# Turning probability blocks with a diagonal of reciprocals, and a reordered entry into the second attention

## What was changed

- `turn` calls a plain matmul with the block of unweighted exponentials as one operand and a 128x128 diagonal of reciprocals as the other, in place of a transpose by the identity. This holds for both attentions.
- `weigh` on POOL writes that diagonal (the identity times the column of reciprocals, 128x128, four places in the tile `bsb`) in place of multiplying up to 1024 columns of exponentials. In `attend1` it waits for the last use of `bsb`.
- In `attend2` the norm of the last state-space group runs before and in the first steps of the loop, among the products of `ga` 7, and `load_ys` is spread over 16 steps behind the values of head 1.
- The fillers have another pattern over the steps (`fills`).
- POOL makes the low parts of the `bs` weights in quarters of 256 columns, over four steps.
- The first two tiles of gated heads are split in the last steps of `attend2`, with other buffers for them; three of their loads are issued early in place of five.

```diff
+    def diag(self, g):
+        return self.bsb[:, 128 * (g % 4):128 * (g % 4) + 128]
...
 def fills(s):
-    if s < 6:
-        return (3, 4, 3, 2, 2, 1, 1, 0)[s + 2]
-    return 1 if 16 <= s < 128 else 0
+    if s < 16:
+        return 2 if s < 5 else 0
+    return (0, 1, 1, 1, 1, 2, 1, 1)[s % 8] if s < 126 else (0, 2, 2, 0)[s - 126]
...
             for j in js:
                 o = bk * 512 + (j - js[0]) * 128
-                t = self.op.transpose(K.ps[2][:, o:o + 128], K.w(p)[:, j * 128:(j + 1) * 128],
-                                      K.c_id)
+                t = self.op.matmul(K.ps[2][:, o:o + 128], K.w(p)[:, j * 128:(j + 1) * 128],
+                                   K.diag(g), start=True, stop=True)
             t.then_inc(*self.done("turn", A, g, half))
...
         self.run(self.late)
         self.fillers = [by_halves(("ga", 7), x, "gatanh")]
+        self.fill(2)
+        for _ in range(5):
+            next(self.side)
         for s in range(-2, 130):
+            if s == -1:
+                for _ in self.side:
+                    pass
...
+    def low_by_quarters(self, i, u):
+        K = self.K
+        for q in range(4):
+            a, b, r = (o + 256 * q for o in (u * 2048, u * 2048 + 1024, i % 3 * 1024))
+            self.wait_ge(*K.at("whi", i))
+            self.op.tensor_tensor(K.hl[:, b:b + 256], K.raw[:, r:r + 256],
+                                  K.hl[:, a:a + 256].bitcast(F32),
+                                  ALU.subtract).then_inc(*self.done("wlo", i))
+            yield
...
-    def weigh(self, A, g, qt, p, causal):
+    def weigh(self, A, g):
         K = self.K
-        nk = (qt + 1) * 128 if causal else 1024
         rd = K.st[:, 4 * (g % 16) + 2:4 * (g % 16) + 3]
-        pw = K.w(p)[:, 0:nk]
+        if A == 1:
+            for m in range(4):
+                self.wait_ge(*K.at("zbias", m))
         self.wait_ge(*K.at("rd", A, g))
-        self.op.tensor_scalar(pw, pw, rd, 0.0, ALU.mult,
+        self.op.tensor_scalar(K.diag(g), K.c_id, rd, 0.0, ALU.mult,
                               ALU.add).then_inc(*self.done("weighed", A, g))
...
-            if s in (2, 4):
-                self.low_y(3, (s // 2 - 1,))
+                self.weigh(2, s + 2)
+            if s in (-2, -1):
+                self.low_y(3, (s + 2,))
+            if s % 16 in (6, 7, 8, 9) or -1 <= s < 3:
+                next(self.quarters, None)
+            if s in (127, 129):
+                self.heads_low(s // 2 - 63)
...
         for s in range(-2, 130):
-            if s == 2:
+            if s == 0:
                 self.heads(1, "qk")
                 for _ in self.side:
                     pass
                 self.heads(1, "fcum")
+            if s == 4:
+                self.fetch(("ga", 7))
                 self.wait_ge(*K.at("gate2", 7, 0))
                 self.wait_ge(*K.at("gate2", 7, 1))
                 self.op.dma_start(d["ga"][7], w(7)
                                   ).then_inc(*self.lands("gate_out1", "stored_ga", 7))
-                for h in (0, 1):
-                    self.load_ys(h)
                 self.heads(1, "v")
+            if 5 <= s < 21:
+                self.load_ys((s - 5) % 8, (s - 5) // 8)
```

More of the change, by code:

```diff
@@ L515 @@
 GS2 = 18
-YA_LOW = (0, 2, 3, 6, 14, 1) + YA
-YA_HIGH = (4, 5, 15, 10, 11, 12, 13, 7)
+YA_LOW = (0, 3, 6, 1, 4, 5) + YA
+YA_HIGH = (2, 14, 15, 10, 11, 12, 13, 7)
 YT = (18, 19, 20, 21, 16, 17, 12, 13)
@@ L1289, in attend2 @@
                 self.fillers = [by_halves(("bs", 7), ys, "m1")]
[L1290 to L1295, removed]
+            self.fill(fills(s))
             if 0 <= s < 128:
                 self.turn(2, s, 7 - s % 8, PROB[s % 3], True)
-            if s == 1:
-                for _ in self.side:
-                    pass
         self.flush()
@@ L2159, in attend2, with heads_high @@
                 self.soft(2, s + 2, 7 - (s + 2) % 8, PROB[(s + 2) % 3], True)
[L2160 to L2163, removed]
+            if s == -2:
+                for _ in self.side:
+                    pass
+            if s in (126, 128):
+                self.heads_high(s // 2 - 63)
+    def heads_high(self, n):
+        K = self.K
+        if n < 6:
+            self.wait_ge(*K.at("ya_in", n))
+        else:
+            self.wait_ge(*K.at("ya", n))
+        if n == 0:
+            self.wait_ge(*K.at("scores", 2, 119))
+        elif n == 1:
+            self.wait_ge(*K.at("top", 2, 119))
+        elif n == 2:
+            self.wait_ge(*K.at("product", 2, 63))
+            self.wait_ge(*K.at("top", 2, 127))
+        for h in (0, 1):
+            self.high(K.w(YA_LOW[n]), K.wrr(YA_HIGH[n]), h, "ya", n, h)
     def last(self):
@@ L2168, in last @@
         self.fetch(("ba", 0), 1)
[L2169 to L2176, removed]
-            for h in (0, 1):
-                self.high(w(YA_LOW[n]), K.wrr(YA_HIGH[n]), h, "ya", n, h)
+        for n in range(2, 8):
+            self.heads_high(n)
         self.fetch(("ba", 1), 1)
@@ L3205, in attend2 @@
                 self.back(2, g, g // 8, 7 - g % 8, w(YA[g // 16 % 2]))
-            if s == -1:
-                next(self.side)
+            if s == -2:
+                for _ in self.side:
+                    pass
             if s > 2 and s % 16 == 2:
@@ L3216, in attend2, with heads_low @@
                 self.fillers = [weighted(7, 23)]
-            self.fill(4 if s >= 126 else fills(s) if s >= 16 else 0)
+            if s >= 16:
+                self.fill(fills(s))
             if 0 <= s < 128:
                 self.turn(2, s, 7 - s % 8, pt2(K, (s // 2) % 2), True)
[L3220 to L3223, removed]
+            if s in (127, 129):
+                self.heads_low(s // 2 - 63)
+        self.fill(4)
+    def heads_low(self, n):
+        self.low(self.K.w(YA_LOW[n]), self.K.wrr(YA_HIGH[n]), self.K.wrr(YA_LOW[n]), 0, "ya", n, 0)
     def gated_heads(self, p, tile):
@@ L3236, in last @@
         self.fetch(("ba", 0), 1)
-        for n in range(8):
-            x = YA_LOW[n]
-            self.low(w(x), K.wrr(YA_HIGH[n]), K.wrr(x), 0, "ya", n, 0)
+        for n in range(2, 8):
+            self.heads_low(n)
+            if n == 3:
+                self.flush()
         self.fetch(("ba", 1), 1)
@@ L3323, in __init__ @@
         super().__init__(K, "pool", op)
+        self.by_quarters = False
+        self.quarters = steps(0)
+    def low_by_quarters(self, i, u):
+        K = self.K
+        for q in range(4):
[5 more added lines that the diff above has]
+            yield
     def weight(self, i, u):
@@ L3329, in weight @@
         hi = K.hl[:, u * 2048:u * 2048 + 1024]
+        if self.by_quarters:
+            self.run(self.quarters)
+            self.quarters = self.low_by_quarters(i, u)
+            return
         self.wait_ge(*K.at("whi", i))
@@ L3425, in attend1 @@
             if s + 2 < 64:
-                self.weigh(1, s + 2, (s + 2) % 8, 18 + (s + 2) % 4, False)
+                self.weigh(1, s + 2)
             if s in (8, 9, 12, 13, 16, 17):
@@ L3601, in attend2 @@
         self.fetch(("za", 7))
+        self.by_quarters = True
         self.fillers = [gate(7)]
         self.mask(0, 7)
+        self.fill(2)
         for s in range(-2, 130):
@@ L3612, in attend2, with heads_low @@
             if s + 2 < 128:
-                self.weigh(2, s + 2, 7 - (s + 2) % 8, PROB[(s + 2) % 3], True)
-            if s in (2, 4):
-                self.low_y(3, (s // 2 - 1,))
+                self.weigh(2, s + 2)
[3 more added lines that the diff above has]
+                next(self.quarters, None)
+            if s in (127, 129):
+                self.heads_low(s // 2 - 63)
+        self.run(self.quarters)
+        self.by_quarters = False
+    def heads_low(self, n):
+        self.low(self.K.w(YA_LOW[n]), self.K.wrr(YA_HIGH[n]), self.K.wrr(YA_LOW[n]), 1, "ya", n, 1)
     def last(self):
@@ L3620, in last @@
         self.fetch(("ba", 0), 1)
-        for n in range(8):
-            x = YA_LOW[n]
-            self.low(w(x), K.wrr(YA_HIGH[n]), K.wrr(x), 1, "ya", n, 1)
+        for n in range(2, 8):
+            self.heads_low(n)
         self.fetch(("ba", 1), 1)
@@ L4062, in attend2 @@
         self.heads(0, "v")
-        self.fetch(("ga", 7))
         self.wait_ge(*K.at("zasilu", 7))
@@ L4091, in attend2 @@
                 self.load_factor("gs", p)
+            if s > 16 and s % 16 == 10:
                 self.fetch(("bs", p))
@@ L4097, in attend2 @@
             if s == 120:
-                for n in range(5):
+                for n in range(3):
                     self.load_heads(n)
@@ L4105, in load_heads, with load_ys @@
         self.wait_ge(*K.at("stored_ya", n))
-        if n == 3:
+        if n == 2:
             self.wait_ge(*K.at("product", 2, 59))
[L4108 to L4111, removed]
         else:
-            self.wait_ge(*K.at("scores", 2, 119))
+            self.wait_ge(*K.at("scores", 2, 119 if n < 2 else 127))
         self.op.dma_start(K.w(YA_LOW[n]), K.d["ya"][n]
```

(11 more changed lines are left out.)

## What the kernel has to compute

```python
# first block: 8 heads, all 1024 keys for every block of 128 queries
s = einsum('bqkgd,bskd->bkgqs', qi, k) * scale
p = softmax(s, axis=-1)
o = einsum('bkgqs,bskd->bqkgd', p, v)
...
# second block: 16 heads, causal, keys up to q1 only
s = einsum('bhqd,bhkd->bhqk', q[:, :, q0:q1], k[:, :, :q1]) * scale
s = s + fcum[:, :, q0:q1, None] - fcum[:, :, None, :q1]
prob = softmax(where(kpos <= qpos, s, -inf))
o = einsum('bhqk,bhkd->bhqd', prob, v[:, :, :q1])
...
yg = y * silu(z_ssm)                       # state-space branch, 4 groups of 256 columns
yg = yg * rsqrt(mean(yg * yg) + eps) * ssm_norm_g
p_ssm = y_ssm @ w_branch_ssm
p_att = (o * silu(z_att)) @ w_branch_att
out = (sigmoid(g_ssm) * p_ssm + sigmoid(g_att) * p_att) @ w_out
```

## The kernel as it stood

| | |
|---|---|
| median of 3 runs | 2639.21 us (2638.44 to 2641.15) |
| profiled execution, its own time | 2640.13 us |
| profiled execution, span of the trace | 2638.3 us |
| PE busy | 2497.2 us, 95% of the span |
| DVE busy | 1594.8 us, 60% |
| POOL busy | 1300.5 us, 49% |
| ACT busy | 1209.0 us, 46% |
| HBM traffic | 125 GB/s over the span |

### One profiled run, no edit

How to read it: one execution, slowest core, us unless ns; L and a number is a source line. 1 busy time by engine, 2 the same in 40 slices (tenths; PEclk the granted TensorE clock), 3 DMA queues, 4 the chain that set the end, 5 groups by cost and what they waited for, 6 DMA issues and landing times.

```text
span 2638.3 us, 33070 instructions
## 1 busy us (share of the span) xinstructions
PE 2497.2 (95%) x12674; PEld 2085.9 (79%) x12674; DVE 1594.8 (60%) x2472; ACT 1209.0 (46%) x1871; POOL 1300.5 (49%) x995
## 2 busy tenths in 40 slices
PE   5999999999999999999999999999999588988998
PEld 3788898877888888787888888888887577777786
DVE  7654998486555656666633333366666477776433
ACT  4343887344444443333533333335543465665232
POOL 0212544438787754442777677434224354543433
PEclk8999999999999999999999999999999899999998
DMA  6233001412221238352244442322213776664452
GB/s 269 64 120 128 1 1 70 130 64 104 76 93 72 91 126 286 130 173 96 98 160 157 154 168 97 135 80 73 96 65 112 241 199 176 187 173 144 152 184 96
DMA packets 100780, 332.45 MB, mean 126 GB/s; under 512 B 11888, under 2 KB 12016, under 8 KB 100624
## 3 DMA queue, kind: packets, MB, share of 16 engines
q1 hardware_dynamic: 100624, 330.35, 37.0%
HBM read 252.05 MB, written 78.25 MB: 125 GB/s over the span
## 4 chain that ended last, share of the span: by engine, by line
PE 75%; DVE 12%; ACT 5%; POOL 3%; issue 2%; DMA 1%; SPq 1%; DVEq 0%; ACTq 0%; POOLq 0%
PE ps L1015 10%; PE ps L1016 10%; PE ps L1017 10%; PE ps L629 8%; PE ps L631 7%; PE ps L630 7%; PE ps L863 4%; PE ps L840 3%; PE ps L1072 3%; PE ps L1073 3%; PE ps L1074 3%; DVE wf L3024 2%; PE ps L822 2%; PE ps L821 2%; DVE wr L2543 1%
## 5 line engine op out<-in xcount | busy, mean ns | idle before, releaser
L3331 POOL TENSOR_TENSOR hl<-raw,hl 128x1024 fp32r<-128x1024 f32 x137 | 340.8, 2490 | 760.6 <-ACT hl L1391 760.6
L629 PE MATMUL ps<-ht,hl 128*128 128x512 f32 x1168 | 479.3, 410 | 27.8 <-DVE wf L3183 16.1
L631 PE MATMUL ps<-ht,hl 128*128 128x512 f32 x1168 | 459.6, 393 | 0.0
L630 PE MATMUL ps<-ht,hl 128*128 128x512 f32 x1168 | 459.3, 393 | 0.0
L3407 POOL TENSOR_SCALAR wf<-wf,st 128x1024 f32<-128x1024 f32 (+1 forms) x192 | 174.0, 906 | 293.0 <-DVE st L2529 293.0
L629 PEld LDWEIGHTS ps<-ht,hl 128*128 128x128 f32 x1168 | 222.1, 190 | 77.3 <-DVE wf L3183 19.5
L631 PEld LDWEIGHTS ps<-ht,hl 128*128 128x128 f32 x1168 | 221.3, 190 | 48.3
L630 PEld LDWEIGHTS ps<-ht,hl 128*128 128x128 f32 x1168 | 222.3, 190 | 41.6 <-issue 1.5
L2338 DVE TENSOR_TENSOR ps<-ps,wf 128x512 f32<-128x512 f32 x164 | 114.3, 698 | 220.7 <-PE ps L1017 220.3
L1015 PE MATMUL ps<-wr,hl 128*128 128x512 f32 x576 | 225.2, 391 | 2.0 <-POOL hl L3471 1.3
L1017 PE MATMUL ps<-wr,hl 128*128 128x512 f32 x576 | 224.3, 389 | 0.0
(11 more groups left out here) (291 smaller groups left out, 5690.2 us busy)
## 6 DMA issues: line engine op xcount, KB each, us to landing
raw<-in_wst SPq DMA_DIRECT2D x243, 512.0 KB, 3.6
wf<-scratch_rows SPq DMA_DIRECT2D x32, 512.0 KB, 6.3
scratch_g<-wf SPq DMA_DIRECT2D x22, 512.0 KB, 2.6
wf<-scratch_g SPq DMA_DIRECT2D x44, 256.0 KB, 4.3
wf<-in_xT SPq DMA_DIRECT2D x16, 512.0 KB, 7.8
htf<-in_wst SPq DMA_DIRECT2D x16, 512.0 KB, 15.2
scratch_ys<-wr SPq DMA_DIRECT2D x16, 512.0 KB, 4.9
wr<-scratch_kh SPq DMA_DIRECT2D x32, 256.0 KB, 5.2
```

Of the source, the lines that this page charges most:

```text
L629: self.op.matmul(out, wh, xh[:, c], start=(j == 0), stop=False)
L630: self.op.matmul(out, wh, xl[:, c], start=False, stop=False)
L631: t = self.op.matmul(out, wl, xh[:, c], start=False, stop=(j == kt - 1))
L3331: self.op.tensor_tensor(K.hl[:, u * 2048 + 1024:u * 2048 + 2048], K.raw[:, i % 3 * 1024:(i % 3 + 1) * 1024], hi.bitcast(F32), ALU.subtract ...
```

## On the chip

Run time went up by 2.4%.

The changed kernel takes 2706.34 us (median of 4 runs, 2704.53 to 2708.19), against 2640.18 us for the kernel before in the same runs: a ratio of 1.0244, with a 95% interval of 1.0232 to 1.0256. It is 66 us slower.

A forecast was written before the change was run, and what follows sets the result against it. The prediction took TensorE to bound both attentions. It summed 58 + 66 us of added turn work less 25, 17 and 8 us given back to +74 us, thus 2713 us, with a range of 2685 to 2738 us.

The forecast's parts named there:

- 58 us of added work: First attention: 64 x 8 turned blocks, eight costing 0.91 us more; without TensorE slack, nearly all of 58 us reach the end.
- 66 us of added work: Second attention: turning 16 x 36 blocks by the plain matmul adds 66 us of TensorE work.
- 50 given back: Second attention: the total the change gives back, from terms of 25, 17 and 8 us.
- those 25 us: Second attention's body: 25 of 33.7 idle us go, by lighter weighing, quartered lows, new filler pattern and the longer turn.
- 17 us of idle time there: Second attention's entry: 17 of 27.5 idle us go; head 1's values clear the state-space loads, but the norm's chain precedes scores.
- 8 for the clock and the end: Second attention: 8 us gained for the entry's clock of 0.79 and the idle time behind the last step.
- The other side: Turn by a diagonal runs as one pass, no added TensorE work: about 2589 us; chance of faster by over 0.2%: 0.06.

The follow-up runs named there:

- the reorder: The changed kernel with transposes and weighing of whole rows back in both attentions, all else as changed: 2643.78 us, ratio 1.000 to the kernel before.

## Afterwards

### Why the prediction was right

The prediction was 2713 us, in a range of 2685 to 2738; 2706.3 were measured, 66 more than before.

**The main cause.** The change is slower because a turn by a plain product of two 32-bit operands goes to TensorE as two matmul instructions, where the transpose goes as one: eight blocks held the engine for 1.71 us in place of 0.79. That the second instruction is the cause was shown by changing it alone: with the first attention's operands written as fp32r, which makes one instruction of each turn with the same diagonal and the same waits, the kernel took 2653.0 us in place of 2706.3. Putting the transposes back there gave the same, 2653.5. With the operands of both attentions written so, it took 2628.9 us, 12 under the kernel before. In the profiles, whose spans differ by 64 us, the first attention's last product with the values starts 54.6 us later, and the second attention adds 10.0.

The Trainium skill has both sides of this, in pieces. "TensorE: Matmul & The Clock Gate", Part 4: PE-mode transpose, says that a transpose is a matmul in a mode of its own, with the data as one operand and the identity as the other. The trace agrees in that the transposes are listed as single matmuls. "FP8 and Floating Point Precision", TensorE Precision Notes, says that true FP32 takes four passes through the array; the trace shows two instructions and 2.2 times the time of a transpose, not the passes, so the number of passes is not shown here.

**Right: the first attention.** The prediction took nearly all of 58 us of added work as lost, since TensorE was busy for 161.6 of 165 us there. Changing that turn alone was worth 52.9 us. The size is a little too large because the longer turn covered waits that the prediction took as nothing. Before the change VectorE was nearly as full (158 of 165 us), and TensorE's weight loads waited for it, 2.0 us in seven of the steps up to 429 us:

```profile
PEld ps L863 <- DVE htf L2552: 2.0, 7, 0.4
```

In the changed kernel they wait for nothing from 270 to 492 us. At the start of the stage a wait of 2.8 us for GpSimd's weighing became one of 1.5 us for VectorE.

**Right in sum, mixed in its parts: the second attention.** The prediction counted 66 us of added work and 50 given back, net 16; the stretch grew by 10.0. TensorE's idle time went about as forecast: in the body of the stage, 33.7 us of 297 before, 25 were to go, and from the last long wait to the end of the stretch 5.7 us of 332.7 are left:

```profile
2168.60:2501.30 332.70, 327.02 (x2202) 294.91 (x2203) 223.57 (x670) 184.26 (x440) 113.23 (x244) 0.99 0.56 164
```

What made it go was judged less well. The prediction put those 25 us down to the lighter weighing, the quartered lows and the new filler pattern taking waits away, with the longer turn hiding others. The runs give a different account of the stretch, by its length in each profile and TensorE's idle time in it:

| second attention | us | step | idle |
|---|---|---|---|
| before | 406.4 | | 66.8 |
| new entry and early splits, transposes, old pattern, whole lows | 386.9 | -19.5 | 52.6 |
| the same with the new pattern and quartered lows | 405.7 | +18.8 | 68.5 |
| the diagonal in place of weighing rows, one instruction for a turn | 391.1 | -14.6 | 43.6 |
| two instructions for a turn: the change | 416.4 | +25.3 | 19.7 |

These are single profiles, so a step may be off by a few us, and in the fourth row the exponentials and diagonals are rounded to fp32r as well. Three things stand out.

- The filler pattern and the quarters gave nothing of themselves. With rows weighed by GpSimd (up to 1.1 us for 1024 columns) they cost 19 us together: TensorE's waits on GpSimd grew from 13.5 to 37.8 us. With the diagonal, which takes GpSimd about 0.4 us at any length, those waits are 6.9 us with one instruction and 2.4 with two. The prediction listed three parts of the change as gains side by side; two of them are a loss without the third. Whether they pay with it no run shows: the diagonal was not run under the new entry with the old pattern and whole lows. The fastest kernel tried, 2620.6 us, has none of the three.
- The second instruction adds about 62 us of work to this stretch, by 1.71 against 0.85 us for eight blocks, and 25 reach the end on top of the reorder and the diagonal. TensorE's idle time falls by 24 us with it, and its granted clock is 0.99 in place of 0.95. So, in this order of steps, about half of the 47 us of idle time that went did so by the longer turn itself, which the prediction named last. Set alone into the kernel before, with its entry and pattern, the two-instruction turn cost 38 us here.
- The entry was judged a little too high. The prediction took 17 us of idle time there and 8 for the clock and the end; the new entry with the early splits gave 19.5. But the wait for the values of head 1 did not vanish: 7.9 us stood in place of its 12.6 at the load of the first gate factor, among the spread loads, and 13.5 us in the kernel with transposes, the old pattern and whole lows. The DMA engines are full there either way (share 1.03 and 0.99).

**The other side.** The prediction named, as the strongest way to a faster kernel, a turn that runs as one instruction, at about 2589 us. Made to run so in both attentions, the kernel took 2628.9 us: faster, as said, but by 12 us and not 50, because TensorE still stood idle for 43.6 us of the second attention, 34.9 of them waiting for VectorE's low parts. Without its longer turn those waits come back.

### What to carry to other kernels

Before a transpose is given arithmetic to do, find a plain product of the same operand types in the trace and count its instructions against the program's products: a product of 32-bit operands appeared twice for each here, and the transpose once. Where TensorE is full, the whole of it is lost; where it waits, the added work fills waits first, so the turn alone cost 53 us of 58 in one attention and 38 of 66 in the other. Parts of one change that touch the same chain of waits are not to be summed one by one: the filler pattern and the quartered lows together cost 19 us with the old weighing under them.

### What the runs showed of the hardware

A single 128x128 matmul with its own weights took about 0.1 us of TensorE in a row of eight, whether it was a transpose (0.79 us for eight) or an fp32r product (0.85), while an fp32r product of 512 columns took 0.23 us: four times the columns for about twice the time. The Trainium skill, "TensorE: Matmul & The Clock Gate", Back-to-back issue gap, gives about 81 ns for a matmul of 128 columns and 131 ns for one of 512 in a stream of weight loads and matmuls; for these operands the traces show both slower, and they decide.

TensorE's granted clock falls with the long waits of the entry. Behind the 7.9 us wait of the changed kernel, which ends at 2168.71, and in the 4 us behind the 7.2 us wait of the kernel before it reads, by stretch:

```profile
2168.00:2175.00 7.00, 6.29 (x32) 6.03 (x33) 3.68 (x14) 2.20 (x6) 1.59 (x4) 0.61 0.95 322
```

```profile
2085.00:2089.00 4.00, 2.62 (x11) 2.13 (x10) 2.80 (x7) 1.95 (x7) 1.54 (x2) 0.50 1.05 396
```

0.50 is the lower of its two levels, 1.2 GHz in place of 2.4. Products of 512 columns, 0.23 us apart in the first attention, are 0.43 us apart behind that wait of the changed kernel:

```profile
2171.41 0.63 PE L632 MATMUL ps<-ht,hl 128*128 128x512 f32 x1
2171.84 0.63 PE L633 MATMUL ps<-ht,hl 128*128 128x512 f32 x1
```

So such a wait costs its length and some slower products behind it. Over the second attention the granted clock was 0.96 before and 0.99 after.
